# A decoder layer on one core: head sums and the centring product as pairs of single-pass products, and cached keys dealt out anew

## The edit

The sums of the 8 query heads, of the 8 channel groups and of the key heads 1 to 7, and the 8 centring products, are no longer one float32 product per half. ScalarE copies the operand into a high part (`q_sq_hi`, from head 1 of the keys on `k_sq_hi`), VectorE subtracts to get `sq_lo`, and TensorE adds two fp32r products per half. The first key head stays as it was. `centre` becomes fp32r. The sum of a later key head moves from place 6 to place 10. The pages get a new list: in units 10 to 23 three in even and two in odd periods, from 24 on two in even and three in odd ones. The periods in which a sample is summed and its values multiplied follow, and `low_keep` moves ahead of the rest of the pages, except that one page of a sample already begun goes first.

```diff
+K_UNIT = [u for u in range(K_PERIOD, U_OUT) for _ in range(3 if (u % 2 == 0) == (u < U_KV) else 2)]
+K_WIDE = len([u for u in K_UNIT if u < U_KV])
...
-V_UNIT_PAGES = ((0, 16, (3, 3, 2)), (1, 19, (2, 2, 2, 2)), (2, 23, (3, 3, 2)), (3, 26, (3, 3, 2)),
-                (4, 29, (3, 3, 2)), (5, 32, (3, 3, 2)), (6, 35, (3, 3, 2)), (7, 38, (3, 3, 2)))
+V_UNIT_PAGES = ((0, 16, (3, 3, 2)), (1, 20, (3, 3, 2)), (2, 23, (3, 3, 2)), (3, 26, (3, 3, 2)),
+                (4, 29, (3, 3, 2)), (5, 32, (3, 3, 2)), (6, 36, (3, 3, 2)), (7, 39, (3, 3, 2)))
...
# ScalarE
                 act.activation(halves(sq[:, :]) if src is pair else sq[:, :], src, ACT.Square).then_inc(sq_done, 1)
+                if n != 2 * HEADS:
+                    if n > 2 * HEADS:
+                        act.wait_ge(later_ready, n - 2 * HEADS)
+                    act.wait_ge(sq_done, X_SQUARES + n + 1)
+                    act.activation(sq_hi(n)[:, :], sq[:, :], ACT.Copy).then_inc(sq_hi_done, 1)
...
                     act.activation(vg[:, :], y[:, t % 2, :], ACT.Gelu).then_inc(gelu_done, 1)
+                    if i:
+                        act.wait_ge(cm_done, i)
+                    act.wait_ge(gelu_done, 2 * i + 1)
+                    act.activation(q_sq_hi[:, :], vg[:, :], ACT.Copy).then_inc(vg_hi_done, 1)
# VectorE
+            def low_sq(n):
+                dve.wait_ge(sq_hi_done, split_before(n) + 1)
+                dve.tensor_tensor(sq_lo[:, :], sq[:, :], sq_hi(n)[:, :], ALU.subtract).then_inc(sq_lo_done, 1)
+            def low_vg(i):
+                dve.wait_ge(vg_hi_done, i + 1)
+                dve.tensor_tensor(sq_lo[:, :], vg[:, :], q_sq_hi[:, :], ALU.subtract).then_inc(vg_lo_done, 1)
...
                 if u <= U_MLP:
+                    low_sq(t)
...
                         chained(dve.tensor_tensor(o_cm[:, i, :], o_cm[:, i, :], ug[:, :], ALU.mult), cm_done)
+                    if u < U_KV:
+                        low_vg((u - U_MLP - 1) // 2)
                     score_next(early=True)
...
                         weigh_sample(SUM_END.index(u - 1))
+                    if u < U_KV:
+                        low_sq(HEADS + (u - U_MLP - 1) // 2)
...
                         exponents(i - 1)
+                        low_sq(2 * HEADS + i)
...
+                if U_KV < u < U_OUT and u % 2 == 0:
+                    if pages and pages[0] % PAGES:
+                        score_next()
+                    low_keep((u - U_KV - 2) // 2)
                 while pages:
                     score_next()
-                if U_KV < u < U_OUT and u % 2 == 0:
-                    low_keep((u - U_KV - 2) // 2)
# TensorE
-                pe.wait_ge(gelu_done, 2 * i + 1)
+                pe.wait_ge(vg_lo_done, i + 1)
...
+                for x in (q_sq_hi, sq_lo):
+                    for a in range(2):
+                        mm = pe.matmul(pair_ps[:, a, 0:HALF], centre[:, :], x[:, a * HALF:(a + 1) * HALF],
+                                       start=x is q_sq_hi, stop=x is sq_lo)
...
-                    between[6 if i else 5] = lambda i=i: sum_head(2 * HEADS + i)
+                    if i:
+                        between[10] = lambda i=i: sum_split_head(2 * HEADS + i)
+                    else:
+                        between[5] = lambda: sum_head(2 * HEADS)
```

More of the change, by code:

```diff
@@ L216, in k_period, with k_split, k_scored @@
 def k_period(j):
-    return K_PERIOD + j // K_PER[0] if j < K_WIDE else U_KV + (j - K_WIDE) // K_PER[1]
-LAST_K = [k_period(PAGES * b + PAGES - 1) for b in range(SAMPLES)]
+    return K_UNIT[j]
+def k_split(pages):
+    firsts = [i for i, j in enumerate(pages) if i and j % PAGES == 0]
+    return min(firsts + [len(pages), K_MOST])
+def k_scored():
+    scored, waiting = {}, []
+    for u in range(K_PERIOD, U_OUT):
+        pages = waiting + [j for j in range(N_PAGES) if k_period(j) == u]
+        n = k_split(pages)
+        scored |= {j: u for j in pages[:n]}
+        waiting = pages[n:]
+    return scored
+K_SCORED = k_scored()
+LAST_K = [K_SCORED[PAGES * b + PAGES - 1] for b in range(SAMPLES)]
 SUM_END = [p + 1 + (p + 1) % 2 for p in LAST_K]
@@ L257, in k_pages @@
     return [j for j in range(N_PAGES) if k_period(j) == period]
-K_SLOT = [j % 3 if j < K_WIDE else j % 2 for j in range(N_PAGES)]
+K_SLOT = [j % 3 if j < K_WIDE else (j - K_WIDE + (K_WIDE % 3 == 1)) % 2 for j in range(N_PAGES)]
 def k_turn(j):
@@ L320, in build @@
                 k_third = sb("k_third", [P, HEADS * P], where=before_keep)
-                centre = sb("centre", [P, P], where=before_keep)
+                centre = sb("centre", [P, P], F32R, where=before_keep)
             with ExitStack() as plain_keep:
@@ L367, in build @@
         with ExitStack() as mixer:
-            sq = sb("sq", [P, TOK], where=mixer)
+            with ExitStack() as plain_sq:
+                sq = sb("sq", [P, TOK], where=plain_sq)
+            sq_lo = sb("sq_lo", [P, TOK], F32R, where=mixer)
             sb_r = sb("sb_r", [P, TOK], where=mixer)
@@ L388, in build @@
                 vg = sb("vg", [P, TOK], where=mlp)
-                ug = sb("ug", [P, TOK], where=mlp)
+                with ExitStack() as plain_ug:
+                    ug = sb("ug", [P, TOK], where=plain_ug)
+                q_sq_hi = sb("q_sq_hi", [P, TOK], F32R, where=mlp)
                 w_mix = sb("w_mix", [P, HEADS, P], where=mlp)
@@ L395, in build @@
                 soft = sb("soft", [P, CELLS], where=softening)
-            keep_hi = sb("keep_hi", [P, CELLS], F32R, where=mixer)
+            with ExitStack() as keeping:
+                keep_hi = sb("keep_hi", [P, CELLS], F32R, where=keeping)
+            k_sq_hi = sb("k_sq_hi", [P, TOK], F32R, where=mixer)
         with ExitStack() as ffn:
@@ L442, in o_s_ps, with split_before, sq_hi @@
             return out_ps[:, 2 * ((tiles_before(u + 1) - 1) % 2) + 1, HALF:HALF + HEADS]
+        def split_before(n):
+            return n - (n > 2 * HEADS)
+        def sq_hi(n):
+            return k_sq_hi if n > 2 * HEADS else q_sq_hi
         def raw_slot(slot):
@@ L530, in build @@
         sq_done = sem("sq_done")
+        sq_hi_done = sem("sq_hi_done")
+        vg_hi_done = sem("vg_hi_done")
+        vg_lo_done = sem("vg_lo_done")
+        sq_lo_done = sem("sq_lo_done")
         gelu_done = sem("gelu_done")
@@ L691, in _ @@
                 while u >= K_PERIOD - 1 and next_k < N_PAGES and \
[L692 removed]
+                        (k_before(next_k) is None or K_SCORED[k_before(next_k)] <= u):
                     load_k(next_k)
@@ L1567, in _ @@
                 pages = waiting + k_pages(u)
-                later_pages = [j for j in pages[1:] if j % PAGES == 0]
-                n_now = min(pages.index(later_pages[0]) if later_pages else len(pages), K_MOST)
+                n_now = k_split(pages)
                 pages, waiting = pages[:n_now], pages[n_now:]
@@ L2038, in sum_head, with sum_split_head @@
                 sum_features(sq, sq_done, X_SQUARES + n + 1, (ln_done, n + 1)).then_inc(ms_ready, 1)
+            def sum_split_head(n):
+                pe.wait_ge(sq_lo_done, split_before(n) + 1)
+                wait_free(pair_free, (ln_done, n + 1))
+                hi = sq_hi(n)
+                for x in (hi, sq_lo):
+                    for a in range(2):
+                        mm = pe.matmul(pair_ps[:, a, 0:HALF], ones_r[:, :], x[:, a * HALF:(a + 1) * HALF],
+                                       start=x is hi, stop=x is sq_lo)
+                mm.then_inc(ms_ready, 1)
             def centre_values(i):
                 pe.wait_ge(built, 3)
-                pe.wait_ge(gelu_done, 2 * i + 1)
+                pe.wait_ge(vg_lo_done, i + 1)
                 wait_free(pair_free, (centred, i + 1))
-                for a in range(2):
-                    mm = pe.matmul(pair_ps[:, a, 0:HALF], centre[:, :], vg[:, a * HALF:(a + 1) * HALF],
-                                   start=True, stop=True)
+                for x in (q_sq_hi, sq_lo):
+                    for a in range(2):
+                        mm = pe.matmul(pair_ps[:, a, 0:HALF], centre[:, :], x[:, a * HALF:(a + 1) * HALF],
+                                       start=x is q_sq_hi, stop=x is sq_lo)
                 mm.then_inc(mean_ready, 1)
             def sum_values(i, u):
-                pe.wait_ge(sq_done, X_SQUARES + HEADS + i + 1)
+                pe.wait_ge(sq_lo_done, HEADS + i + 1)
                 pe.wait_ge(tok_read, reads_before("turn", u + 1))
                 wait_free(mix_free, (ln_done, HEADS + i + 1))
-                for a in range(2):
-                    mm = pe.matmul(tok_mix[:, a, 0:HALF], ones[:, :], sq[:, a * HALF:(a + 1) * HALF],
-                                   start=True, stop=True)
+                for x in (q_sq_hi, sq_lo):
+                    for a in range(2):
+                        mm = pe.matmul(tok_mix[:, a, 0:HALF], ones_r[:, :], x[:, a * HALF:(a + 1) * HALF],
+                                       start=x is q_sq_hi, stop=x is sq_lo)
                 mm.then_inc(ms_ready, 1)
```

(4 more changed lines are left out.)

6 lines of the change are left out of this document (2 added, 4 removed).

## Baseline

| | |
|---|---|
| median of three runs | 2371.91 us |
| the profiled execution | 2370.9 us |
| its span in the trace | 2369.2 us |
| granted TensorE clock, mean | 0.998 |
| TensorE products busy | 2345.8 us, 99% |
| VectorE busy | 1741.7 us, 74% |
| ScalarE busy | 1134.4 us, 48% |

### Its profile

The page is one execution under the profiler, slowest core; times in us unless marked ns, Lnnn a source line. Parts: engine busy times, 40 slices in busy tenths (PEclk is TensorE's granted clock), DMA queues, the critical chain, the costliest instruction groups (busy, mean ns, idle before and its releaser), DMA issues.

```text
span 2369.2 us, 47735 instructions
## 1 busy us (share of the span) xinstructions
PE 2345.8 (99%) x19984; PEld 2321.1 (98%) x19984; DVE 1741.7 (74%) x2161; ACT 1134.4 (48%) x1664; POOL 399.7 (17%) x398
## 2 busy tenths in 40 slices
PE   8999999999999989999999999999999999999999
PEld 7999999999999989999999999999999999999999
DVE  6368987784655698887878787878888888876333
ACT  6333434444433555555555555554645464645221
POOL 1011211112002300303030303030303030313000
PEclk9999999999999999999999999999999999999999
DMA  6255867665423533839393939392838384786223
GB/s 215 90 187 195 306 248 259 224 205 170 153 105 124 181 101 107 190 107 198 107 198 101 195 108 197 99 195 101 188 116 179 120 178 124 174 185 238 94 90 108
DMA packets 135735, 382.63 MB, mean 161 GB/s; under 512 B 14042, under 2 KB 58458, under 8 KB 126818
## 3 DMA queue, kind: packets, MB, share of 16 engines
q1 hardware_dynamic: 72594, 285.16, 34.5%
q0 software_dynamic: 62640, 94.28, 20.8%
q10 hardware_dynamic: 288, 0.14, 0.0%
HBM read 309.18 MB, written 73.55 MB: 162 GB/s over the span
## 4 chain that ended last, share of the span: by engine, by line
PE 94%; DVE 4%; ACT 1%; DMA 1%; issue 0%; SPq 0%; DVEq 0%; ACTq 0%
PE out_ps L1994 25%; PE tok_mix L2268 16%; PE pair_ps L2268 13%; PE out_ps L2341 10%; PE out_ps L2252 9%; PE out_ps L2268 8%; PE pair_ps L2341 5%; PE tok_mix L2341 2%; PE out_ps L2147 1%; PE pair_ps L2033 1%; DMA w_raw<-w_units 1%; DVE op_lo L1891 1%; PE out_ps L2433 0%; PE tok_mix L2132 0%; DVE f L1879 0%; DVE f L1884 0%
## 5 line engine op out<-in xcount | busy, mean ns | idle before, releaser
L1994 PE MATMUL out_ps<-x_hi,w_hi 128*128 128x260 f32 x1792 | 376.8, 291 | 9.7 <-DVE w_lo L1544 7.8
L1188 ACT ACTIVATE w_hi<-w_sum 128x1024 fp32r<-128x1024 f32 (+1 forms) x252 | 215.4, 855 | 306.2 <-DVE w_sum L1700 211.0
L1994 PE MATMUL out_ps<-x_hi,w_lo 128*128 128x260 f32 x1792 | 361.1, 283 | 0.0
L1994 PE MATMUL out_ps<-x_lo,w_hi 128*128 128x260 f32 x1792 | 360.7, 283 | 0.0
L1188 ACT ACTIVATE w_hi<-w_raw 128x1024 fp32r<-128x1024 f32 (+1 forms) x306 | 261.4, 866 | 136.3 <-PE out_ps L2252 102.4
L1688 DVE TENSOR_TENSOR w_lo<-w_sum,w_hi 128x1024 fp32r<-128x1024 f32 (+1 forms) x252 | 244.4, 970 | 109.8 <-ACT w_hi L1188 109.1
L896 POOL DMA_DIRECT2D h_dram<-staging x110 | 152.8, 1542 | 916.3 <-DVE staging L1849 898.7
L2268 PE MATMUL tok_mix<-op_hi,w_lo 128*128 128x260 f32 x1056 | 298.1, 282 | 0.0
L2268 PE MATMUL tok_mix<-op_lo,w_hi 128*128 128x260 f32 x1056 | 297.5, 282 | 0.0
L2268 PE MATMUL tok_mix<-op_hi,w_hi 128*128 128x260 f32 x1056 | 297.1, 281 | 0.3 <-DVE w_lo L1688 0.3
L1994 PEld LDWEIGHTS out_ps<-x_hi,w_hi 128*128 128x128 f32 x1792 | 278.5, 189 | 18.4 <-issue 14.5
(11 more groups left out here) (333 smaller groups left out, 6012.6 us busy)
## 6 DMA issues: line engine op xcount, KB each, us to landing
w_raw<-w_units SPq DMA_DIRECT2D x239, 512.0 KB, 4.0
w_raw<-w_units SPq DMA_DIRECT2D x57, 1024.0 KB, 4.9
w_fifth<-w_units SPq DMA_DIRECT2D x58, 512.0 KB, 3.6
h_dram<-staging POOLq DMA_DIRECT2D x110, 260.0 KB, 6.9
k_ring<-cache_k SPq DMA_DIRECT2D x50, 512.0 KB, 5.4
v_ring<-cache_v POOLq DMA_DIRECT2D x43, 512.0 KB, 4.9
h_dram<-part POOLq DMA_DIRECT2D x50, 260.0 KB, 6.9
acc<-cache_v POOLq DMA_DIRECT2D x21, 512.0 KB, 5.0
```

The costliest lines, as they stand in the source:

```text
L1188: act.activation(dst, src, ACT.Copy).then_inc(hi_done, 1)
L1994: mm = pe.matmul(out_ps[:, 2 * (t % 2) + a, 0:HALF], w[:, u % 2, cols], x[:, a * HALF:(a + 1) * HALF], start=first and n == 0, stop=last a ...
```

## Measured

About level: a run takes 0.23% more time than it did.

The changed kernel takes 2377.12 us (median of 15 runs, 2374.08 to 2380.43), the kernel before in the same runs 2371.91 (15 runs, 2370.51 to 2376.09): a ratio of 1.0023, 95% interval 1.0016 to 1.0030. So it is slower by 5.2 us; the prediction said 2.3 us slower, 2374.2. The profiled execution, the second shortest of the 15, took 2375.45 us with a span of 2373.5, 4.3 more than the span before.

A forecast was written before the change was run, and what follows sets the result against it. TensorE bounds the kernel, with VectorE also full between units 17 and 20. -12.1 - 1.6 + 0.3 + 6.5 + 7.7 + 1.5 = +2.3 us on the profiled 2370.9, plus 1.0 to the median: 2374.2, range 2360 to 2384.

The forecast's parts named there:

- case A: Whole kernel: the gain is nearly cancelled by waits in VectorE's late periods, 2374.2 us; chance 0.45.
- Spared, 12.1: TensorE: 31 float32 sums replaced by split ones, each sparing 0.39 us, 12.1 us in all.
- Unit 2, 0.3: Query units: the sum for head 1, late in unit 2, delays the `low_w` behind it by about 0.3 us.
- VectorE's lateness: Takes 18, 19, 20 and 21 come 4.4, 3.0, 1.0 and 4.2 us late, period 31 starts 9.2 late.
- The price of a copy and a subtraction, and the chain: ScalarE copy about 0.6 us, VectorE subtraction 0.70; odd MLP units need 3.6 us from take to centring product.
- MLP waits, 6.5: TensorE waits 1.6 us in unit 18, 1.6 in 19, 3.0 in 21, 0.3 for periods 11, 13, 15, 23.
- Unit 31, 4.1: Key units: the sum waits 4.1 us, `attend` 1.6 more, unit 35's place 2 2.0; together 7.7.
- The clock, 1.5: Behind unit 31's wait the clock halves, costing between 0 and 2.6 us, taken as 1.5.
- - 1.6: The two old kinds of TensorE wait, at a turn and at a centring product, go: 0.9 + 0.7 us back.
- B: New page list keeps VectorE ahead; no waits, 2358.5 us, or a third of them, 2363.7; chance 0.28.
- C: Four pages through two buffers in period 30 set the pace: 8 to 12 us above the forecast, 2384; chance 0.22.
- D: Split sum is no faster, weight loads bind at 0.76 us; 8.7 of the gain missing, 2383; chance 0.05.

The follow-up runs named there:

- experiment 9: Changed kernel with at most three pages a period, three page buffers up to page 40 and float32 centring products: 2363.61 us, ratio 0.9966.
- Experiment 6: Changed kernel with three page buffers up to page 40, four pages a period still allowed: 2373.09 us, ratio 1.0004.
- experiment 3: Changed kernel with the new page list but all sums and centring products in float32, later key sums at place 6: 2377.82 us, ratio 1.0025.
- experiment 8: Changed kernel with the eight centring products back in float32, without the gelu's copies and subtractions: 2368.46 us, ratio 0.9983.

## Looking back

### Why the prediction was right, and which terms were off

The forecast, case A, came about: the split is spared as predicted, VectorE's late periods give it back, and the result is slightly slower. By its own terms:

- **Spared, 12.1.** Right: 0.39 at the sum shown above, 0.40 at the centring product (0.72 against 1.12 for the product and one more pair, from experiment 9).
- **Unit 2, 0.3.** TensorE waited 0.25 for `w_lo`.
- **VectorE's lateness.** Take 18 came 4.0 us behind the start of its unit (4.4 predicted), take 20 0.9 (1.0), take 21 3.2 (4.2), and period 31 began 9.0 late (9.2). Take 19 came 1.5 late and not 3.0; the clock explains that (below).
- **The price of a copy and a subtraction, and the chain.** 0.64 and 0.70 where 0.6 and 0.70 were taken; 3.6 us from take to product, as predicted.
- **MLP waits, 6.5.** 2.07 + 0.22 + 1.95 + 2.30 in the rows, with 0.27 in unit 15: 6.8. The total is right, the places partly. Unit 18 waited 2.07 (1.6 predicted), and ahead of that turn VectorE waited 0.98 for an early page that had not landed, which the prediction did not have. Whether the new order of the loads makes that page late was not tested at four pages a period. Unit 21 waited 1.95 (3.0). Unit 19 waited 0.22 instead of 1.6: behind unit 18 TensorE ran at the lower clock, and VectorE caught up. Experiment 6 shows it, whose program is the same up to page 34: there the clock stayed up, take 19 came 3.0 late as predicted, and unit 19 waited 1.75. Unit 24 was not foreseen. Its early page is the first through two buffers, and VectorE waited for it:

```profile
341.13 1.22 DVE L1503 TENSOR_TENSOR k_ring<-k_ring,q_rows 128x1024 f32<-128x1024 f32 x1 [3.97 <-DMA k_ring<-cache_k]
```

  The prediction used the switch from page 42 to 35 only for period 30. That the buffers are the cause is shown by experiment 6, where it goes with a third buffer up to page 39. They are not enough by themselves: with the same buffers no page waits there in experiment 3, and in experiment 8 one waits 1.77 us and TensorE not at all. Why the load is in time in one and not in the other wasn't settled.
- **Unit 31, 4.1.** It waited 4.30, and period 30's fourth page waited 1.56 for its buffer, against 1.8 predicted. `attend` waited 0.36 (1.6 predicted) and the reader of `keep_lo` 0.57 (2.0): both over-sized. At `attend` the likely reason is that the work behind the sum ran at the lower clock while VectorE went on; for unit 35 it stays open. Together 5.2 in place of 7.7.
- **The clock, 1.5.** The term that was most off: three half-clock stretches, 4.4 us. The prediction had one, behind the longest wait, and did not expect waits of 2 us to be followed by one. The term is not a plain addition, though: the 1.5 behind unit 18 stands in place of the 1.5 that unit 19 would have waited longer.
- **What was left out:** the 0.24 us that a wait loses beyond its shown idle time, for the three centring products and the sum 1.0.

With the measured terms: -12.1 - 1.6 + 0.3 + 6.8 + 5.2 + 4.4 + 1.0 = +4.0. The last pair of unit 55 starts at 811.31 in place of 807.26, 4.05 later, and the spans differ by 4.3. The forecast's +2.3 came close partly because two misses offset each other: 2.5 too much for the key units, 2.9 too little for the clock.

The medians are 5.2 apart, and the changed kernel's runs spread over 6 us. The number of half-clock stretches does not account for that: nine runs have the mean granted clock of the profiled one, 0.996, and took 2375.45 to 2380.43, and the one run at 0.998, the level of the kernel before, took 2376.13, longer than the profiled one. So with the clock up the change was no cheaper there. What differs between the runs stays open, since one execution was profiled.

Of the rivals, B (the list keeps VectorE ahead) needed take 21 less than 1 us late and period 31 less than 5; they were 3.2 and 9.0, and by experiment 3 the list alone, with its sums at place 6, costs as much as the whole change. C needed a lateness of 12 us in period 31 and waits beyond; neither came. D is refuted by the 0.72.

Two things the prediction did not see. The parts do not add: split alone +5.8, list alone +5.8, both +5.2, since the list takes VectorE's load off the MLP units as a whole and piles it up in periods 17, 20 and 30. And the parts differ in worth: undoing the centring split alone gives 8.7 us back, because its chain of 3.6 us stands in the periods with no room.

### What to carry to other kernels

Before a faster product is bought with work on another engine, look at the stretch in which that work falls, not at the engine's mean: there were 26% free over the span and 2% in units 17 and 19. A cap on the work per period (three pages, not four) and buffers that last as long as the crowded stretch were worth as much as all 31 replaced products, 12.5 against 12.1 us. A part that lengthens a chain into a full stretch should be measured alone; here the centring product was not worth splitting. With the capped list and all 23 sums split (experiment 9) the kernel is 8.1 us below the one before, against 23 x 0.39 = 9.0 that the sums spare; no run has that list without split sums, so what they alone bring there is not shown.

### What was not expected of the hardware

A wait's length does not tell by itself whether the clock falls behind it. In the changed kernel waits of 2.07, 1.95 and 4.30 us were followed by a stretch at the lower level (a mean granted clock of 0.68 to 0.72 over the next 5 to 6 us), one of 2.30 by none. In experiment 6 the turn of unit 18 waited 2.21:

```profile
252.49 0.66 PE L2140 MATMUL tok_mix<-ident,vg 128*128 128x128 f32 x4 [2.21 <-DVE vg L1675]
```

The stretches from that wait on show the full clock:

```profile
251.00:255.00 4.00, 2.51 (x21) 2.51 (x22) 3.86 (x7) 1.74 (x2) 0.00 (x0) 1.00 0.07 28
255.00:262.00 7.00, 7.00 (x83) 6.60 (x82) 6.62 (x15) 0.79 (x2) 1.06 (x2) 1.00 0.81 297
```

The Trainium skill ("TensorE: Matmul & The Clock Gate", section "HAM oscillation — how this bites in real kernels") describes waits between bursts that throw the clock back; three of these waits agree, two do not, and no run here shows what sets them apart.
